# Making the window-mask products of the second layer's latent attention on GpSimd in place of VectorE

**Trace summary.** One profiled execution on the slowest core, in us unless ns is written; L12 is line 12 of the kernel. 1 busy time (PEld: TensorE's weight loads), 2 busy tenths in 40 slices (PEclk: granted clock), 3 DMA queues, 4 the chain that ended last, 5 costly groups with the idle time before them and its releaser, 6 DMA issues.

```text
span 3208.6 us, 47930 instructions; the slowest of 8 cores (3169.9 to 3208.6 us)
## 1 busy us (share of the span) xinstructions
PE 2658.7 (83%) x14850; PEld 1400.7 (44%) x14850; DVE 1711.0 (53%) x2807; ACT 1672.0 (52%) x2298; POOL 846.2 (26%) x867
## 2 busy tenths in 40 slices
PE   1777678999998789999957777687878858999999
PEld 0333333343433356666623333233333323566666
DVE  2355513555511489369345664466665325892891
ACT  1566446788854167146137764465665322670670
POOL 2233202222210134124134442122222112440340
PEclk9988879999999899999979888899999989999999
DMA  8343095222143844764852103311212348449437
GB/s 167 74 98 66 17 193 106 45 47 47 26 104 76 220 108 76 137 111 76 139 120 73 42 12 68 113 41 40 54 37 66 91 101 207 92 72 160 95 69 145
DMA packets 129305, 291.07 MB, mean 91 GB/s; under 512 B 29856, under 2 KB 57248, under 8 KB 115744
## 3 DMA queue, kind: packets, MB, share of 16 engines
q0 software_dynamic: 25792, 145.11, 26.6%
q1 hardware_dynamic: 103264, 142.90, 16.0%
HBM read 379.18 MB, written 53.67 MB: 135 GB/s over the span
## 4 chain that ended last, share of the span: by engine, by line
PE 56%; DMA 16%; DVE 11%; issue 7%; ACT 6%; SPq 2%; POOL 2%; DVEq 0%; ACTq 0%; POOLq 0%
PE psall L896 35%; PE psall L1059 9%; DMA xc<-xs 5%; PE psall L1006 5%; PE psall L1024 4%; DMA xc<-xp 3%; DMA rt<-asb 2%; ACT PT L1175 2%; DVE xc L1316 2%; DMA rb<-r_mid 2%; DVE zt L1428 1%; PE psall L949 1%; DVE PT L1385 1%; DMA yp<-xq 1%; DMA r_mid<-rt 1%
## 5 line engine op out<-in xcount | busy, mean ns | idle before, releaser
L896 PE MATMUL psall<-h,ring 128*128 128x343 bf16 (+2 forms) x5632 | 978.7, 332 | 95.2 <-DVE zt L1430 62.4
L1175 ACT ACTIVATE PT<-psall,gn 128x1024 bf16<-128x1024 f32 (+1 forms) x592 | 629.8, 1104 | 456.6 <-PE psall L1006 446.6
L896 PEld LDWEIGHTS psall<-h,ring 128*128 128x128 bf16 x5632 | 544.7, 98 | 502.1 <-issue 159.7
L1182 ACT ACTIVATE zt<-psall,cwT 128x341 f32<-128x341 f32 (+2 forms) x704 | 472.1, 671 | 360.2 <-PE psall L896 303.3
L1059 PE MATMUL psall<-actT,ring 128*128 128x341 bf16 (+2 forms) x2816 | 484.8, 332 | 33.6 <-DVE xq L1445 25.1
L1024 PE MATMUL psall<-PT,VA 128*128 128x512 bf16 (+2 forms) x1248 | 332.8, 360 | 56.1 <-DVE asb L1392 32.7
L1059 PEld LDWEIGHTS psall<-actT,ring 128*128 128x128 bf16 x2816 | 276.9, 99 | 230.1 <-issue 56.6
L1006 PE MATMUL psall<-QA,KT 128*128 128x512 bf16 (+2 forms) x1248 | 337.0, 363 | 16.2 <-DVE dummy L883 12.6
L1528 POOL TENSOR_TENSOR actT<-zt,zt 128x341 bf16<-128x341 f32 (+1 forms) x264 | 240.1, 910 | 407.3 <-ACT zt L1189 311.4
L1424 DVE SCALAR_TENSOR_TENSOR zt<-psall,cwT,zt 128x342 f32<-128x342 f32 (+1 forms) x528 | 303.2, 574 | 58.4 <-DVE zt L1422 4.6
L1422 DVE SCALAR_TENSOR_TENSOR zt<-psall,cwT,zt 128x342 f32<-128x342 f32 (+1 forms) x528 | 299.0, 566 | 4.3 <-ACT zt L1182 4.1
(11 more groups left out here) (145 smaller groups left out, 2477.3 us busy)
## 6 DMA issues: line engine op xcount, KB each, us to landing
ring<-w_up POOLq DMA_DIRECT2D x66, 1024.0 KB, 8.7
ring<-w_down POOLq DMA_DIRECT2D x48, 704.0 KB, 9.2
xc<-xs SPq DMA_DIRECT2D x128, 256.0 KB, 6.0
mring<-w_mod POOLq DMA_DIRECT2D x24, 1024.0 KB, 11.6
xc<-xp SPq DMA_DIRECT2D x64, 256.0 KB, 9.4
xs<-xc SPq DMA_DIRECT2D x64, 256.0 KB, 8.2
rb<-r_mid SPq DMA_DIRECT2D x48, 256.0 KB
xc<-xs SPq DMA_DIRECT2D x64, 170.5 KB, 14.9
```

The costliest lines, as they stand in the source:

```text
L896: last = mm(out, lhsT=l, rhs=r, start=(i == 0), stop=(i == len(pairs) - 1))
L1175: ac(out=pt[:, :, 0:w], in_=score(s)[:, :, 0:w], func=AF.Exp, bias=negB[:, st.L:st.L + 1], scale=0.125).then_inc(*sg["a_x"].mark(g))
L1182: ac(out=buf[(s["ph"], st.L)]["zt"][s["x"] % (7 if st.S else 4)][:, 0:ln], in_=one_bank(s["fring"], s["m"])[:, a0:a0 + ln], func=AF.Identi ...
```

**Timings so far.**

| what | us |
|---|---|
| time, median of 3 runs | 3217.89 (3211.9 to 3362.71) |
| the profiled execution: its own time / span | 3210.18 / 3208.6 |
| PE, DVE, ACT, POOL busy in the span | 2658.7, 1711.0, 1672.0, 846.2 |
| second layer's second stage, 1995 to 2612 us | 617 |
| PE, DVE, ACT, POOL busy in that stage | 484.9, 348.1, 328.9, 128.0 |

**Task.**

```python
def window_attention_with_context(q, k, v, k_ctx, v_ctx, sink):
    ...
    def one_block(args):
        qi, bi = args
        start = bi * Q_BLOCK
        kw = lax.dynamic_slice_in_dim(kp, start, span, axis=1)
        vw = lax.dynamic_slice_in_dim(vp, start, span, axis=1)
        qpos = start + jnp.arange(Q_BLOCK)
        kpos = start - WINDOW + jnp.arange(span)
        local = (jnp.abs(kpos[None, :] - qpos[:, None]) <= WINDOW) & (kpos[None, :] >= 0) & (kpos[None, :] < t)
        mask = jnp.concatenate([local, ctx_mask], axis=1)
        return attend(qi, jnp.concatenate([kw, k_ctx], axis=1), jnp.concatenate([vw, v_ctx], axis=1), mask, sink)
```

**Modification.** The products `PT = PT * mask` of a slot, two or three for each local slot, move from VectorE's step to GpSimd's, at the same place in the list of steps. They wait for the same exponential, and the product with the values waits for GpSimd's semaphore `g_m` in place of `d_m`. Shapes, data types, buffers and the order of all steps stay.

```diff
@@ tensor_engine, the product with the values
                 if any(x[4] or x[5] for x in s["sl"]):
-                    pe.wait_ge(sg["d_m"], s["g"])
+                    pe.wait_ge(sg["g_m"], s["g"])
@@ vector_engine
-            elif k == "at1" and any(x[4] or x[5] for x in s["sl"]):
-                b = buf[(s["st"].grp, s["st"].L)]
-                pt = b["PT"][s["x"] % len(b["PT"])]
-                dve.wait_ge(sg["a_x"], s["g"])
-                for kc, c0, ncol, at, lo, hi in s["sl"]:
-                    for on, e0, mk in ((lo, at, maskB), (hi, at + ncol - 128, maskA)):
-                        if on:
-                            p = pt[:, :, e0:e0 + 128]
-                            i = tt(out=p, in0=p, in1=mk[:].unsqueeze(1).broadcast_to([128, 2, 128]), op=ALU.mult)
-                            i.then_inc(*sg["d_m"].mark(s["g"]))
@@ gpsimd_engine
+            elif k == "at1" and any(x[4] or x[5] for x in s["sl"]):
+                b = buf[(s["st"].grp, s["st"].L)]
+                pt = b["PT"][s["x"] % len(b["PT"])]
+                pool.wait_ge(sg["a_x"], s["g"])
+                for kc, c0, ncol, at, lo, hi in s["sl"]:
+                    for on, e0, mk in ((lo, at, maskB), (hi, at + ncol - 128, maskA)):
+                        if on:
+                            p = pt[:, :, e0:e0 + 128]
+                            i = g.tensor_tensor(out=p, in0=p, in1=mk[:].unsqueeze(1).broadcast_to([128, 2, 128]), op=ALU.mult)
+                            i.then_inc(*sg["g_m"].mark(s["g"]))
```

More of the change, by code:

```diff
@@ L653 @@
         "a_set a_ad a_q a_v a_u a_vb a_x a_n a_z a_up "
-        "d_set d_mod d_ad d_q d_rope d_v d_vb d_m d_n d_wo d_up d_dn d_bar "
-        "g_set g_ad g_q g_n g_z").split()
+        "d_set d_mod d_ad d_q d_rope d_v d_vb d_n d_wo d_up d_dn d_bar "
+        "g_set g_ad g_q g_n g_m g_z").split()
 DSIGS = (["m_par", "m_cv", "m_ca"] + [f"m_r{i}" for i in range(4)] + [f"m_w{i}" for i in range(2)] + [f"m_x{i}" for i in range(20)]
```

**Estimate beforehand.** TensorE, busy for 485 of 617 us, was taken to bound the second layer's second stage, and its 132 us of waiting could move. Sum: 3218 - 28 - 8 + 15 + 5 = 3202 us, range 3170 to 3240.

**Effect.** The edit cost 0.79% of the run time.

The changed kernel took 3243.65 us, the kernel before 3217.93 us, ratio 1.0079 with a 95% interval of 1.0051 to 1.0107. (The ratios leave out runs in which the cores of a die were slowed at a lower clock whatever the kernel; the medians do not.) The forecast was 3202 us, and the time lies above its range.

What follows compares the result with a forecast made beforehand.

Steps and rivals of the forecast that it cites:

- wait for VectorE's convolution: Second layer's second stage: TensorE's up-projections wait for VectorE to empty one of two banks, 57.6 us; 25 to 30 would go.
- waits for VectorE's other work: Second layer's second stage: some 8 us of TensorE's waits for VectorE's work other than the convolution would go.
- wait for masks: Product with the values: where GpSimd waits for `rb` ahead of a mask, 1 us more for some 15 units.
- waits that come of ScalarE's wait for the gate product: ScalarE's 21.3 us wait grows because masks stand ahead of the gate product; part reaches TensorE, say 5 us.
- the strongest way to a slower time: Masks, gate products and `rb` waits in GpSimd's in-order queue hold up ScalarE and TensorE; the kernel takes about 3260 us.
- VectorE's relief: Second layer's second stage: VectorE loses 95.7 us of mask products and 73.9 us of standing still before them.
- The masks' price: A 256-wide mask takes an estimated 0.7 us on GpSimd against 0.4 on VectorE; 240 of them are 168 us.

**Why the prediction was wrong.**

The main cause: on GpSimd's in-order queue the masks stood ahead of the MLP's gate product, whose inputs were ready. ScalarE, also in order, stood still at the tanh, which overwrites one of the tiles that this product reads, with exponentials behind it. With only the gate product moved ahead of the masks, ScalarE's wait for it fell from 79.7 to 18.0 us and the kernel went from 1.0079 to 0.9976 times the time of the kernel before; the same move in the kernel before gave 0.9990.

The forecast was a sum of TensorE's waits in the stage. Here are its terms beside the profiles (means of the six cores with complete records; the stage grew from 664.2 to 681.3 us):

| term | forecast, us | measured, us |
|---|---|---|
| wait for VectorE's convolution | -28 | -28.1 (55.3 to 27.2) |
| waits for VectorE's other work | -8 | -2.9 |
| wait for masks | +15 | +12.1 (23.5 to 35.6) |
| waits that come of ScalarE's wait for the gate product | +5 | +17.4 (0.6 to 18.0) |
| TensorE's busy time | not in the sum | +17.6 (499.6 to 517.2) |

- **The step that failed is the term for ScalarE's wait for the gate product**, put at 5 us because only "part of this" would reach TensorE. On core 7 the wait grew by 64 us (15.4 to 79.7), in 24 pieces of about 3.3 us, and such a piece delays an exponential, and with it scores, masks and the product with the values. TensorE's scores then waited 18.0 us for exponentials, 0.6 before. The forecast had named this very chain as the strongest way to a slower time, and priced it as unlikely. It could have been seen: between an exponential and the next tanh ScalarE can have as little as one step of 0.8 us, while GpSimd has to make up to three masks, estimated at 0.7 us, and a product of 1.5 us.
- **The clock was missing from the sum.** TensorE's waiting in the stage is the same before and after (164.6 and 164.1 us). The 17 us that were lost are busy time: 517.2 in place of 499.6 us for the same matmuls, at a mean granted clock of 0.895 in place of 0.912. That is 26 us more at 1.2 in place of 2.4 GHz, which explains at most 13 of the 17 us; the rest is open. In place of few long waits TensorE had many short ones close together: on core 7, 77 of 0.5 to 1.5 us in place of 45, and 20 longer ones in place of 31. Of 88 falls of the clock on four cores 34 had no wait of 1.6 us or more in the few microseconds before, and none of 68 in the kernel before. With the gate product ahead of the masks it was 2 of 64, and the busy time was 498.8 us again, so this too hung on the queue. The Trainium skill, "TensorE: Matmul & The Clock Gate", Part 1, describes a gate that halves the clock of an engine that hasn't been busy enough; the trace agrees in the level, and shows a fall behind a stretch with 1.50 of 4 us worked.
- **The term for the convolution came out partly by luck.** With the gate product ahead of the masks the wait was 37.7 us, and with no masks on any engine 37.8. So VectorE's relief is worth some 18 of the 28 us. The other 10 came only with the loss; that TensorE, held up elsewhere, reached VectorE later is likely but not shown. Of the 8 us forecast for VectorE's other work 2.9 came, as the product with the values waited longer for the copy of its sums (19.5 to 25.9 us). With no masks at all the kernel was 36 us faster (17 to 55), but 23 us of waiting for masks went there too.
- **The masks' price held, and their direct cost only as a number.** 0.7 us was estimated and 0.68 measured. TensorE's wait for them was to grow by 15 us, where GpSimd waits for the DMA `rb` ahead of a mask. But GpSimd now comes late to `rb`: its wait for it fell from 266.6 to 28.6 us on core 7, and only 13.5 of the 35.0 us that TensorE waited for masks there lie behind one. Nearly all of the rest lies behind masks that GpSimd began as soon as their exponential was there.
- **VectorE's relief was also smaller than its 95.7 us of masks.** Its busy time in the stage fell only by 56 us (353.9 to 298.2 on core 7), as some of its other instructions took longer: the small addition to `rt` 792 ns in place of 255. The masks on GpSimd are not needed for that: with no masks on any engine VectorE was busy for 303.8 us there, and the addition took 693 ns. Even with the gate product ahead of the masks, the move won nothing that is clear of the noise (657.5 us of stage against 654.0 with the masks on VectorE and the same earlier gate product). Beside 627.0 us with no masks at all, TensorE's 30 us of waiting for masks on GpSimd is the largest item of the difference. Which share of it the held instructions have was not tried.

**What to carry to other kernels.**

Before moving work to an idle engine, list what already stands in that engine's queue and who waits for it: a low busy share (26% here) says nothing about the order. Work that must wait for a late input should go behind work whose inputs are ready, above all when another in-order engine stops for the latter. Look too at whether that engine needs the result or, as the tanh here, only the tile: a tanh into a tile of its own wouldn't have to wait, which was not tried. And add up not only TensorE's waits: the same total, cut into many short waits close together, ran here at a lower clock.

**What the hardware showed that was not expected.**

- GpSimd held VectorE far more than planned for. In the kernel before (core 7), VectorE's 128x256 bf16 mask took 0.28 us with no GpSimd instruction beside it, and 1.25 us beside one of GpSimd's gate products. With products of the masks' shape added on GpSimd at the same time its mean went from 0.40 to 0.73 us, and that of the 128x8 addition from 0.26 to 0.91 us (but 0.69 us with no masks on any engine, beside GpSimd's older products). With masks on GpSimd and the gate product ahead of them VectorE's 128x512 product took 1460 ns, and 784 with the masks on VectorE. The convolution steps, which read one operand from PSUM, stayed at 748 ns. The Trainium skill, "SBUF — State Buffer", section "Who interferes with whom", says that a VectorE instruction with two SBUF inputs, or one in a two-port mode, shares a port pair with GpSimd and that the second to start waits for the whole of the first; these rows agree.
- A 128x256 bf16 product took 0.68 us on GpSimd and a 128x512 float32 product 1.28 us, 2.7 and 2.5 ns for each element of a partition: bf16 gave nothing.
